# Rotary phase of keys and queries in a retention layer: halves swapped by row copies on ScalarE in place of permutation products on TensorE, and the rotations at other places

## The diff under test

ScalarE writes the other half of each head into the tile of rotated keys or queries by four copies of 32 rows, two of them with scale -1; the permutation constant and its two products and banks go. The key copies stand after the fourth head of the softmax, the query copies after the last. VectorE rotates the keys within the last round of the attention loop, and the queries right behind that loop, ahead of `f_new` and of the bias of the past scores. The product of the sine is now read from SBUF. The scores of the second four heads come after those of the sample.

```diff
-            for i in range(4):
-                banks.wait_read(pe, ("rq", (G_RQ, i)))
-
-            def partner(name, src, b):
-                use = ("partner", name)
-                banks.open(pe, use, b)
-                flat = src[:].rearrange("p c t -> p (c t)")
-                for half in range(2):
-                    mm = pe.matmul(banks.one(use, 2 * BANK)[:, BANK * half:BANK * half + 2 * NO], perm[:],
-                                   flat[:, 2 * NO * half:2 * NO * half + 2 * NO], start=True, stop=True)
-                mm.then_inc(banks.full(use), 1)
-
             def turn_values(name, rows, cols, first=None):
 
                 for half in range(2):
...
                         mm = pe.transpose(out[0:rows, P * i:P * i + P], rv_t[:, 4 * half + i, cols], e.ident[:])
                     mm.then_inc(banks.full(use), 1)
 
-            banks.wait_read(pe, ("rk_own", (G_RK, 3)))
-            partner("k", e.rk_t, 6)
             turn_values("v_nat", P, slice(0, P))
-            partner("q", rq_t, 2)
             turn_values("v_nat_new", DL, slice(P, NO), 4)
             out = e.single(pe, "new_sums")
             banks.wait_read(pe, "f_new")
...
             score_past(0)
 
             pe.wait_ge(q_ready, 2)
-            for half in range(2):
-                if half == 1:
-                    own(G_RG + 1, "rg", 0)
+            def own_scores(half):
+
                 use = ("scores", half)
                 out = e.single(pe, use)
                 for i in range(4):
...
                     mm = pe.matmul(out[:, P * i:P * i + P], k_rot[:, h // 2, 0:P], q_pad[:, h // 2, h % 2, 0:P],
                                    start=(i == 0), stop=True, skip_group_check=True)
                 mm.then_inc(banks.full(use), 1)
+
+            own_scores(0)
+            own(G_RG + 1, "rg", 0)
             out = e.single(pe, "scores_new")
             for c in range(HP):
                 mm = pe.matmul(out[0:DL, SROWS * c:SROWS * c + SROWS], k_rot[:, c, P:NO], q_pad[:, c, :, P:NO],
                                start=(c == 0), stop=True, skip_group_check=True)
             mm.then_inc(banks.full("scores_new"), 1)
+            own_scores(1)
...
+            def swap_halves(dst, src, ready):
+
+                for first in range(0, P, DK // 2):
+                    other = first ^ (DK // 2)
+                    act.activation(dst[first:first + DK // 2], src[other:other + DK // 2], ACT.Copy,
+                                   scale=-1.0 if first % DK == 0 else 1.0).then_inc(ready, 1)
+
             act.activation(e.warm[:], e.one[:], ACT.Exp)
             banks.wait_written(act, ("g_t", KD - 1))
             for c in range(HP):
...
                     act.wait_ge(inv_ready, h + 1)
                     banks.wait_read(act, ("s", h))
                     act.activation(probs[h % 2], probs[h % 2], ACT.Copy, scale=inv[:, h:h + 1]).then_inc(probs_scaled, 1)
+                if c == 1:
+                    banks.wait_read(act, ("rk_own", (G_RK, 3)))
+                    act.wait_ge(const_landed, 16 * CONSTANTS)
+                    swap_halves(k_rot, e.rk_t, k_partner)
 
             def take(use, dst, src):
                 banks.wait_written(act, use)
...
                     act.wait_ge(past_scored, j - 1)
                 take(use, past_t[j % 2][:, 0:2, :], banks.one(use, 2 * BANK).rearrange("p (c t) -> p c t", c=2))
 
+            for i in range(4):
+                banks.wait_read(act, ("rq", (G_RQ, i)))
+            swap_halves(q_rot, rq_t, q_partner)
...
+            cos_, sin_ = (t[:].unsqueeze(1).broadcast_to([P, HP, NO]) for t in (cos_t, sin_t))
+
+            def turn(dst, src, ready):
+                dve.wait_ge(ready, 4)
+                dve_steps.did(dve.tensor_tensor(dst[:], dst[:], sin_, ALU.mult))
+                dve_steps.did(dve.tensor_tensor(src[:], src[:], cos_, ALU.mult))
+                dve_steps.wait(dve)
+
             greatest(0)
             greatest(1)
             after_state_products()
...
                     greatest(2 * c + 2)
                     greatest(2 * c + 3)
                 take_between(4 * c + 2)
+                if c == HP - 1:
+                    dve.wait_ge(const_landed, 16 * CONSTANTS)
+                    turn(k_rot, e.rk_t, k_partner)
+                    dve.tensor_tensor(k_rot[:], k_rot[:], e.rk_t[:], ALU.add).then_inc(k_ready, 1)
+                    dve.wait_ge(k_ready, 1)
+                    dve.tensor_tensor(k_dec[:], k_rot[:], k_decay_t[:], ALU.mult).then_inc(k_ready, 1)
                 take_output(c)
                 if c + 1 < HP:
                     invert(2 * c + 2)
...
                     banks.free(use), 1)
 
 
+            turn(q_rot, rq_t, q_partner)
+            dve.wait_ge(cleared, 1)
+            halves = (slice(0, DK), slice(DK, 2 * DK))
+            for odd, rows in enumerate(halves):
+                dve_steps.did(dve.tensor_tensor(q_pad[rows, :, odd, :], q_rot[rows], rq_t[rows], ALU.add))
+            dve_steps.wait(dve)
+            for odd, rows in enumerate(halves):
+                dve.tensor_tensor(q_dec[rows, :, odd, :], q_pad[rows, :, odd, :], q_decay_t[rows], ALU.mult).then_inc(
+                    q_ready, 1)
             banks.wait_written(dve, "f_new")
             dve.tensor_copy(f_new[:], banks.one("f_new", H)[0:DL, :]).then_inc(banks.free("f_new"), 1)
             banks.wait_written(dve, "later")
...
                               flat_l.unsqueeze(2).broadcast_to([P, TPP * H, DL]), 1.0 / SCALE, None, ALU.mult).then_inc(
                                   s_bias_ready, 1)
 
-            dve.wait_ge(const_landed, 16 * CONSTANTS)
-            cos_ = cos_t[:].unsqueeze(1).broadcast_to([P, HP, NO])
-            sin_ = sin_t[:].unsqueeze(1).unsqueeze(1).broadcast_to([P, 2, 2, NO])
-
-            def turn(name, dst, src):
-                use = ("partner", name)
-                banks.wait_written(dve, use)
-                dve.tensor_tensor(dst[:].rearrange("p (b c) t -> p b c t", b=2),
-                                  banks.one(use, 2 * BANK).rearrange("p (b c) -> p b c", b=2)[:, :, 0:2 * NO].rearrange(
-                                      "p b (c t) -> p b c t", c=2), sin_, ALU.mult).then_inc(banks.free(use), 1)
-                dve_steps.did(dve.tensor_tensor(src[:], src[:], cos_, ALU.mult))
-                dve_steps.wait(dve)
-                banks.wait_read(dve, use)
-
-            turn("k", k_rot, e.rk_t)
-            dve.tensor_tensor(k_rot[:], k_rot[:], e.rk_t[:], ALU.add).then_inc(k_ready, 1)
-            dve.wait_ge(k_ready, 1)
-            dve.tensor_tensor(k_dec[:], k_rot[:], k_decay_t[:], ALU.mult).then_inc(k_ready, 1)
-            turn("q", q_rot, rq_t)
-            dve.wait_ge(cleared, 1)
-            halves = (slice(0, DK), slice(DK, 2 * DK))
-            for odd, rows in enumerate(halves):
-                dve_steps.did(dve.tensor_tensor(q_pad[rows, :, odd, :], q_rot[rows], rq_t[rows], ALU.add))
-            dve_steps.wait(dve)
-            for odd, rows in enumerate(halves):
-                dve.tensor_tensor(q_dec[rows, :, odd, :], q_pad[rows, :, odd, :], q_decay_t[rows], ALU.mult).then_inc(
-                    q_ready, 1)
             banks.wait_written(dve, "new_sums")
             dve.scalar_tensor_tensor(new_bias[:], banks.one("new_sums", H)[0:DL, :].unsqueeze(2).broadcast_to(
                 [DL, H, DL]), 1.0 / SCALE, new_mask[:], ALU.mult, ALU.add).then_inc(banks.free("new_sums"), 1)
...
             take_past(1)
 
             dve.wait_ge(decay_landed, 16)
-            for half in range(2):
+            def take_scores(half):
                 use, heads = ("scores", half), slice(4 * half, 4 * half + 4)
                 banks.wait_written(dve, use)
                 dve.tensor_tensor(decay[:, heads, :], banks.one(use).rearrange("p (h t) -> p h t", h=4),
                                   decay[:, heads, :], ALU.mult).then_inc(banks.free(use), 1)
+
+            take_scores(0)
             banks.wait_written(dve, "scores_new")
             dve.tensor_tensor(sc_new[:], banks.one("scores_new", H * DL)[0:DL].rearrange("p (h t) -> p h t", h=H),
                               decay_new[:], ALU.mult).then_inc(banks.free("scores_new"), 1)
+            take_scores(1)
```

More of the change, by code:

```diff
@@ L53 @@
 SR = H * DL
-CONSTANTS = 14
+CONSTANTS = 13
 FIRST = ((0, 1), (1, 2), (2, 4), (4, 6), (6, 8))
@@ L1048, in attend @@
             (0, H * P, H), (1024, H * DV, H), (2048, H * NO, H), (3136, HP * P, HP)))
-        perm, mean_of = sb("perm", [P, P]), sb("mean_of", [P, P])
+        mean_of = sb("mean_of", [P, P])
         cos_t, sin_t = sb("cos_t", [P, NO]), sb("sin_t", [P, NO])
@@ L1066, in attend @@
         q_ready, k_ready = S("ret_q_ready"), S("ret_k_ready")
+        k_partner, q_partner = S("k_partner_ready"), S("q_partner_ready")
         centred, o_squared, o_root, o_taken = S("o_centred"), S("o_squared"), S("o_root_ready"), S("o_taken")
@@ L1368, in sync @@
         def sync(sp):
```

(2 more changed lines are left out.)

## The computation

```python
def rope(x, pos):
    half = x.shape[-1] // 2
    ...
    x1, x2 = xf[..., :half], xf[..., half:]
    return jnp.concatenate([x1 * cos - x2 * sin, x1 * sin + x2 * cos], axis=-1).astype(x.dtype)
...
    rq = rope(rq.reshape(B, L, H_RET, RET_DK), pos)
    rk = rope(rk.reshape(B, L, H_RET, RET_DK), pos) * (RET_DK ** -0.5)
...
    scores = jnp.einsum('blhd,bmhd->bhlm', qf, kf) * decay[None]
    intra = jnp.einsum('bhlm,bmhe->blhe', scores, vf)
    cross = jnp.einsum('blhd,bhde->blhe', qf, S_prev) * jnp.exp(lg[None, :] * (i[:, None] + 1.0))[None, :, :, None]
    kdec = kf * jnp.exp(lg[None, :] * (L - 1.0 - i)[:, None])[None, :, :, None]
    S_new = jnp.exp(lg * L)[None, :, None, None] * S_prev + jnp.einsum('blhd,blhe->bhde', kdec, vf)
```

## The kernel as it stood

| what | value |
|---|---|
| time, median of 3 runs | 501.43 us (499.91 to 503.22) |
| time of the profiled execution | 501.77 us |
| its span, slowest core (core 6) | 499.4 us |
| spans of all 8 cores | 494.4 to 499.4 us |
| busy TensorE / VectorE / ScalarE / GpSimd | 97% / 50% / 30% / 4% |
| chain that ended last: TensorE / VectorE / ScalarE / DMA | 93% / 3% / 2% / 1% |

### Profiler output for the unedited kernel

How to read it: one execution, slowest core, us unless ns; L and a number is a source line. 1 busy time by engine, 2 the same in 40 slices (tenths; PEclk the granted TensorE clock), 3 DMA queues, 4 the chain that set the end, 5 groups by cost and what they waited for, 6 DMA issues and landing times.

```text
span 499.4 us, 8921 instructions; the slowest of 8 cores (494.4 to 499.4 us)
## 1 busy us (share of the span) xinstructions
PE 484.2 (97%) x3795; PEld 430.3 (86%) x3795; DVE 249.3 (50%) x454; ACT 150.5 (30%) x257; POOL 21.0 (4%) x28
## 2 busy tenths in 40 slices
PE   2999999999999999999999989999999999999997
PEld 2988898888887888878988978886899999999997
DVE  2878865518334587723464364358234146744200
ACT  3824240023122395124333131354013113412100
POOL 0000000000000000004000320120000000000000
PEclk9999999999999999999999998999999999999999
DMA  7936014004000644007916799986887988767891
GB/s 187 332 122 217 26 42 149 1 1 162 7 1 1 193 149 158 33 0 229 299 83 212 243 298 298 334 292 226 261 315 268 275 281 306 287 213 252 275 302 61
DMA packets 20030, 92.28 MB, mean 185 GB/s; under 512 B 4072, under 2 KB 6256, under 8 KB 11544
## 3 DMA queue, kind: packets, MB, share of 16 engines
q1 hardware_dynamic: 17352, 74.67, 45.0%
q0 software_dynamic: 2352, 16.91, 10.9%
q10 hardware_dynamic: 288, 0.14, 0.1%
HBM read 90.07 MB, written 1.64 MB: 184 GB/s over the span
## 4 chain that ended last, share of the span: by engine, by line
PE 93%; DVE 3%; ACT 2%; DMA 1%; issue 0%; another core or an unknown queue 0%; ACTq 0%; DVEq 0%
PE psum L223 38%; PE psum L436 8%; PE psum L438 8%; PE psum L437 8%; PE psum L1144 3%; PE psum L538 2%; PE psum L540 2%; PE psum L539 2%; PE psum L471 2%; PE psum L1160 2%; PE psum L270 2%; PE psum L1098 1%; PE psum L1109 1%; PE psum L1085 1%; DMA k_dec<-x_own_t 1%; PE psum L1338 1%
## 5 line engine op out<-in xcount | busy, mean ns | idle before, releaser
L223 PE MATMUL psum<-h,weights 128*128 128x132 f32 x768 | 87.4, 276 | 0.0
L223 PEld LDWEIGHTS psum<-h,weights 128*128 128x128 f32 x768 | 86.9, 190 | 0.0
L223 PE MATMUL psum<-h_own,weights 128*128 128x132 f32 x576 | 69.2, 278 | 0.3 <-ACT v_all L705 0.3
L223 PEld LDWEIGHTS psum<-h_own,weights 128*128 128x128 f32 x576 | 66.4, 190 | 2.5 <-issue 1.8
L436 PE MATMUL psum<-w_high,h_high 128*128 128x512 f32 x168 | 68.1, 406 | 0.0
L438 PE MATMUL psum<-w_high,h_low 128*128 128x512 f32 x168 | 66.4, 395 | 0.0
L437 PE MATMUL psum<-w_low,h_high 128*128 128x512 f32 x112 | 44.4, 396 | 0.0
L438 PEld LDWEIGHTS psum<-w_high,h_low 128*128 128x128 f32 x168 | 31.8, 189 | 7.3
L436 PEld LDWEIGHTS psum<-w_high,h_high 128*128 128x128 f32 x168 | 31.7, 188 | 6.7
L1942 DVE TENSOR_TENSOR normed<-psum,rs 128x132 f32<-128x132 f32 x48 | 14.2, 295 | 43.0 <-PE psum L223 40.9
L223 PE MATMUL psum<-m,weights 128*128 128x132 f32 x256 | 29.0, 276 | 0.0
(11 more groups left out here) (343 smaller groups left out, 707.3 us busy)
## 6 DMA issues: line engine op xcount, KB each, us to landing
weights<-group SPq DMA_DIRECT2D x50, 1024.0 KB, 6.6
weights<-group SPq DMA_DIRECT2D x5, 768.0 KB, 12.4
x_again<-x_before SPq DMA_DIRECT2D x7, 512.0 KB, 9.5
scratch<-x_before_t SPq DMA_DIRECT2D x6, 512.0 KB, 7.7
weights_apart<-group SPq DMA_DIRECT2D x3, 768.0 KB, 9.8
weights<-group SPq DMA_DIRECT2D x3, 512.0 KB, 9.3
x_own<-x_own_t SPq DMA_DIRECT2D x1, 528.0 KB, 18.0
weights<-group SPq DMA_DIRECT2D x2, 256.0 KB, 5.1
```

What stands on the lines that cost most here:

```text
L223: mm = pe.matmul(out[:, 0:NO], w[:, k, P * i:P * i + P], rhs[:, k, :], start=(k == 0), stop=(k == rows - 1))
```

## Measured

New time over old: 0.9892, so faster.

The changed kernel took 496.17 us (median of 10 runs), the kernel before 501.58 us (10 runs). The ratio of the mean times is 0.9892, with a 95% interval of 0.9863 to 0.992: faster by 1.1%.

A forecast was written before the change was run, and what follows sets the result against it. TensorE was taken to bound the kernel. Products (1.9 us) and waits (2.9 us) gave 4.8 us, less 0.4 us for new waits, plus about half of a 1.5 us clock loss: 496.2 us, range 493.4 to 499.6 us.

The forecast's parts named there:

- TensorE's bound: TensorE, busy 97% of the span, bounds the kernel; work or waits removed at 284 to 303 us reach the end.
- The removed products: Two permutation products, 1.14 and 1.06 us, leave TensorE; by the next groups' starts about 1.9 us goes.
- The waits that go: Three TensorE waits on VectorE, 1.33, 0.97 and 0.60 us; nearly all of these 2.9 us expected to go.
- The step that missed: TensorE's 1.33 us wait until VectorE had read the queries' partner bank; expected to go with that bank.
- New waits: 0.4 us taken off for new short waits on banks that ScalarE or VectorE frees.
- The copies: Eight ScalarE copies, about 0.66 us each; key copies fit idle time, query copies could delay a gate tile by 0.3 us.
- The clock: Granted clock fell to 0.85 at 303 to 306 us, some 1.5 us on core 6; about half counted as spared.
- The sum: 1.9 us of products and 2.9 us of waits make 4.8 us, less 0.4 us; 496.2 us forecast.
- The other side: Copies or early rotations hold bank releases in the attention loop; TensorE waits 6 us, time about 503 us; slower by over 1%: 0.05.

## Review

### Why the prediction was right, and where steps missed

**The main cause.** The kernel is faster because a chain of rotations on VectorE no longer stands ahead of the release of a PSUM bank that TensorE wants, and only for that reason do the 1.9 us of the two removed permutation products count. Four numbers show it, all of TensorE's stretch from the last FoX product to the first output product of retention, on cores where neither a clock fall nor a late signal held TensorE. Before, it took 26.8 us. With the products gone but the rotations put back behind the bias it took 26.7 to 26.8 us, and the kernel 0.9982 of the time before (0.9964 to 1.0001). With the rotations early but two products of the same size added again it took 25.7 us, and the kernel 0.9947 (0.9908 to 0.9987). With both parts of the change it took 23.8 us, and the kernel 0.9892. So 0 and 1.1 us alone became 3.0 us together. The last two intervals of the whole kernel overlap a little; the stretch separates the two kernels, and so does the median span of the cores without a clock fall, 493.7 us with the products and 492.2 us without.

**TensorE's bound.** The prediction said that TensorE bounds the kernel and that what leaves its stretch of 284 to 303 us reaches the end. This held: of 3.0 us gained there none was lost later, with 25.8 us for the next section of core 0 in both kernels.

**The removed products.** It gave them 1.9 us. The size was right (0.97 and 0.89 us by the starts when they were added again). But the sum set them beside the waits as if each term could be had alone. TensorE comes earlier to a signal that comes no earlier: with the rotations left late the wait ahead of the transposes of the decayed keys grew from 0.97 to 2.65 us. The chain of waits of the kernel before shows this without an experiment, for it runs on VectorE through this time and holds neither product.

**The waits that go.** It expected 2.9 us from three. The wait on the bias of the new positions (0.97 us) stood on cores 0 to 6, that before the state products (0.60 us) on all 8, and both went. Most of the second was due to the order of the scores: with the old order put back it returned at 0.60 us, for 0.3 to 0.4 us of time.

**The step that missed.** The third wait, 1.33 us before the transposes of past keys, was put down to the bank in which VectorE read the permuted queries, and which the changed kernel no longer has. Cores 0 to 3 show no such wait with the same bank and the same order. On core 6 VectorE itself started the rotation of the queries 1.20 us late, though the product that it waited for had ended; the chain names another core or an unknown queue for it. So a late signal, which came on cores 4 to 7 of that execution, made the wait, and not the bank by itself. (The ends of TensorE's products are modelled in the profile, so the lateness is known only roughly.) Such signals come in the changed kernel too, but hit it less: on core 6 the chain shows 1.61 us of the same kind ahead of an operation of ScalarE that takes transposed past keys, and TensorE waited 0.45 us for ScalarE. So this term was worth nothing on half the cores and about 1.0 us on core 6, where the stretch fell by 4.0 us, from 28.3 to 24.3 us. (It took 30.0 us; 1.7 us is taken off for the slow clock, in which 16 transposes of past keys took 3.63 us and not 1.97 us.) Core 5, whose clock fell in neither trace, agrees: 28.5 to 24.5 us, 4.0 us where cores 0 to 2 gained 3.0.

**New waits.** It allowed 0.4 us. On cores 0 to 3 the profile names one of 0.16 us, before the second gate product, because ScalarE's four query copies and a table load of 1.28 us stand ahead of the first gate tile, which came 1.7 us later against the last FoX products and not 0.3 us, as the prediction allowed; on cores 4 to 7 there are 0.2 to 0.7 us more before the transposes of the decayed keys, on ScalarE.

**The copies.** They took 0.64 us each, 2.6 us for four, against the 0.66 us forecast from an operation on 128 rows, and the key copies fit ahead of the third pair of exponentials. Where the constants landed late (core 0) they began 2.9 us later and still fit, with 0.7 us to spare.

**The clock.** The prediction gave half of 1.5 us for a fall of the granted clock that might be spared. Before, the mean granted clock was below 0.9985 in 46 of 152 core executions, and in all 19 runs at least one core had it. In the changed kernel it was 7 of 88, in 4 of 11 runs; with the products added again 7 of 80. With the rotations late, where TensorE idled 2.0 to 2.8 us at a time, it was 54 of 80. So from kernel to kernel the falls go with TensorE's idle time in the stretch, and not with the two products. On one core with the rotations late TensorE was busy for 0.46 of 3 us, and then the granted clock had a mean of 0.60 over the next 3 us, between its levels of 2.4 and 1.2 GHz. The Trainium skill, page TensorE: Matmul & The Clock Gate, section "What's actually happening", says that a gate lets through half or all pulses by how busy the array has lately been; this fall agrees with it. Which wait leads to a fall is not shown: four cores of the same execution waited 2.7 to 2.8 us and kept 1.00, and the clock of the one above fell again at 317 us, with no wait recorded since 300 us. Since the metric is the slowest of 8 cores, a loss that one core in three has counts in most runs. The median span of cores without a fall went from 495.95 to 492.2 us, that is by 3.7 us, between the 3.0 and the 4.0 us that cores without and with late signals gained in the stretch. The median of the slowest core's span went from 499.3 to 494.3 us, by 5.0 us (19 runs of the kernel before, 11 of the changed one, not side by side).

**The sum.** The forecast was 496.2 us and 496.17 us was measured. That they agree so closely is luck. On cores without late signal the stretch gave 3.0 us (1.9 for the products, 1.0 for the wait on the bias, 0.3 for the order of the scores, less 0.2 for the new wait), where the forecast counted 4.4. The time fell by 5.4 us. The rest fits late signals and clock falls, which the slowest core collects, as the spans above show; no run separates the two, and how late a core enters the stretch counts too.

**The other side.** The strongest way to a slower kernel was that ScalarE's copies or the early rotations hold bank releases in the attention loop, for 6 us in all. Of this 0.16 us came, on the gate tile behind the last FoX product.

What stays open is what makes a signal late. In each of the five traces it came on the four cores of one die and on none of the other: on cores 4 to 7 before and after the change, on cores 0 to 3 in the other three. Those that the chains show were all waits for TensorE. They fell in the time in which GpSimd issued its gathers, but the cores of the other die issued the same gathers at nearly the same times and had none, so the gathers alone are not the cause.

### What to carry to other kernels

Before work is taken from the busiest engine, follow the chain through the stretch: if it runs on another engine there, work taken away only makes a wait longer, and the order of that other engine has to change with it. Small operations that free a bank should not stand behind long ones that nobody wants yet; here a 0.18 us operation behind 7.1 us of rotations held TensorE. The Trainium skill, page Perfetto Trace Analysis, section "Optimization Strategy", advises to find the gaps of the engine that one optimizes and then what updates the semaphore that it waits on. The trace here agrees: the gap of 2.65 us ended when VectorE had read a bank, and moving VectorE's work closed it.

### What the runs showed of the hardware that was not expected

- Signals reached ScalarE and VectorE 0.8 to 2.0 us late, by the chain, on the four cores of one die and on none of the other, in the same program. The same wait must be read on several cores before it is put down to a bank or an order.
- The granted clock fell in 30% of the core executions of before, where TensorE's single waits in the stretch were 0.6 to 1.3 us, in 68% with waits of 2.0 to 2.8 us, and in 8 to 9% with hardly any. A fall cost about 1.7 us. What decides on which core it falls is not shown.
- A ScalarE copy of 32 rows by 528 took 641 ns and a squaring of 128 rows by 528 took 657 ns, so four copies of 32 rows cost four times one operation on all 128.
